# Condition rows of a two-block transformer: kept in memory and loaded on all partitions, instead of TensorE products and copies out of PSUM

## The edit

`row_pe` and `row_act` are gone. At the end of the second feed-forward of each layer of the first block, TensorE transposes the layer's 48 columns of `mods` in one instruction, ScalarE copies them to `mod_rows`, and GpSimd's queue stores them in DRAM (`rows_kept`). Each of the twelve rows is then loaded from there with `partition_broadcast`, 512 KB in sh, sc or gt, as soon as its tile's last reader is done. `norm_pe` now claims its banks, since bank 3 is used by the transpose.

```diff
+ROWS_TURN = FF_TURNS - 1
...
+        mod_rows = sb("mod_rows", [ROWS, P])
+        rows_kept = nc.dram_tensor("rows_kept", (DEPTH, 6 * D), F32).ap()
...
                 turn(j)
+                if j == ROWS_TURN and f in (1, 3):
+                    yield from rows_pe(f // 2)
...
-        def row_pe(l, row, where):
+        def rows_pe(l):
 
             pe.wait_ge(*(yield const_v, ("mods", l)))
-            for half, b in enumerate(where):
-                yield from claim(b)
-                for m in range(4):
-                    at = l * ROWS + row * KT + 4 * half + m
-                    last = pe.matmul(banks[b][:, m * P:(m + 1) * P], mods[:, at:at + 1].broadcast_to([P, P]), ident[:, :],
-                                     start=True, stop=True)
-                last.then_inc(*mod_p.did(("row", l, row, half)))
-                taken[b] = mod_a, ("row", l, row, half)
+            yield from claim(3)
+            pe.transpose(banks[3][0:ROWS, 0:P], mods[:, l * ROWS:(l + 1) * ROWS], ident[:, :]).then_inc(*const_p.did(("rows", l)))
+            taken[3] = const_a, ("rows", l)
...
         def second_block_pe(l):
-            yield from row_pe(l, SHIFT, (0, 1))
-            yield from row_pe(l, SCALE, (2, 3))
...
-            yield from row_pe(l, GATE, (1, 2))
...
-            yield from row_pe(l, 3 + SHIFT, (2, 3))
-            yield from row_pe(l, 3 + SCALE, (4, 5))
...
-            yield from row_pe(l, 3 + GATE, (6, 7))
...
                 act.activation(ht_hi[:, :, :], bank_rows(2), ACT.Copy).then_inc(ht_hi_made, 1)
+                if j == ROWS_TURN and f in (1, 3):
+                    act.wait_ge(*(yield const_p, ("rows", f // 2)))
+                    act.activation(mod_rows[:, :], banks[3][0:ROWS, 0:P], ACT.Copy).then_inc(*const_a.did(("rows", f // 2)))
...
+        def load_row(dst, l, row, loaded):
+            load(dst[:, :], rows_kept[l, row * D:(row + 1) * D].partition_broadcast(P), loaded)
+
+        def store_rows(l):
+            pool.wait_ge(*(yield const_a, ("rows", l)))
+            pool.dma_start(rows_kept[l].rearrange("(r n) -> r n", n=P), mod_rows[:, :]).then_inc(rows_stored, 16)
...
                 load_ln(l, 2)
+                yield from store_rows(l)
+            pool.wait_ge(rows_stored, 16 * DEPTH)
+            load_row(sc, 0, SCALE, sc_loaded)
+            load_row(sh, 0, SHIFT, sh_loaded)
+            load_row(gt, 0, GATE, gt_loaded)
...
                     pool.wait_ge(*(yield mod_v, (("m", l), "x", 1)))
+                    load_row(gt, l, GATE, gt_loaded)
...
+                pool.wait_ge(*(yield mod_v, ("h", l, 1)))
+                load_row(sc, l, 3 + SCALE, sc_loaded)
+                load_row(sh, l, 3 + SHIFT, sh_loaded)
                 yield from gla_joins_pool(l)
+                pool.wait_ge(*(yield mod_v, (("f", l), "x", 1)))
+                load_row(gt, l, 3 + GATE, gt_loaded)
+                if l < DEPTH - 1:
+                    pool.wait_ge(*(yield mod_v, ("h_f", l, 1)))
+                    load_row(sc, l + 1, SCALE, sc_loaded)
+                    load_row(sh, l + 1, SHIFT, sh_loaded)
```

More of the change, by code:

```diff
@@ L335, in build @@
         gain_loaded, gla_loaded = sem("gain_loaded"), sem("gla_loaded")
+        rows_stored, sh_loaded, sc_loaded, gt_loaded = (sem(f"{a}") for a in ("rows_stored", "sh_loaded", "sc_loaded", "gt_loaded"))
         hi_made, lo_made, unit_used = sem("hi_made"), sem("lo_made"), sem("unit_used")
@@ L350, in build @@
         norm_v, norm_a, norm_p = signal("norm_v"), signal("norm_a"), signal("norm_p")
-        const_v, const_a = signal("const_v"), signal("const_a")
+        const_v, const_a, const_p = signal("const_v"), signal("const_a"), signal("const_p")
         evac_a = signal("evac_a")
@@ L363, in build @@
         out_made, scattered, summed = sem("out_made"), sem("scattered"), sem("summed")
-        def row_bank(row):
-            return (0, 2, 1, 2, 4, 6)[row]
         stream, first = unit_plan(w)
@@ L504, in norm_pe @@
             for half in range(2):
+                yield from claim(pair[half])
                 pe.wait_ge(*(yield norm_v, (key, "x", tile, half)))
@@ L1012, in bank_rows, with feed_forward_act @@
             return banks[b][:, :].rearrange("p (m t) -> p m t", t=SEQ)
-        def feed_forward_act(n0, at0, chains=()):
+        def feed_forward_act(f, chains=()):
+            n0, at0 = first["ffn", f], f * FF_TURNS
             for j in range(FF_TURNS):
@@ L1166, in rms_act @@
             act.activation(mine, mine, ACT.Sqrt).then_inc(*mod_a.did((key, "root", tile)))
[L1168 to L1175, removed]
         def gla_decay_act(l):
@@ L1223, in second_block_act @@
                                          ("hi_h", l, tile, half))
-            yield from row_act(l, GATE, gt)
             n = first["tail", l]
@@ L1260, in second_block_act @@
             split_hi(n + 15)
-            yield from row_act(l, 3 + SHIFT, sh, (mod_v, ("h", l, 1)))
-            yield from row_act(l, 3 + SCALE, sc)
             ready_the_root()
@@ L1270, in second_block_act @@
                 yield from turned_hi(mod_a, (mod_p, ("turned_f", l, 1, half)), 4 * half, 1, 4 + half, ("hi_f", l, 1, half))
-            yield from row_act(l, 3 + GATE, gt)
         def router_act():
@@ L1322, in scalar_engine @@
                     act.activation(c_row[:, :], c_row[:, :], ACT.Silu).then_inc(*const_a.did("c"))
-                yield from feed_forward_act(first["ffn", 2 * l], 2 * l * FF_TURNS, [constants_act()] if l == 0 else [])
+                yield from feed_forward_act(2 * l, [constants_act()] if l == 0 else [])
                 ready_the_root()
@@ L1327, in scalar_engine @@
                 yield from mixer_1_act(l)
-                yield from feed_forward_act(first["ffn", 2 * l + 1], (2 * l + 1) * FF_TURNS)
+                yield from feed_forward_act(2 * l + 1)
                 if l < DEPTH - 1:
@@ L1333, in scalar_engine @@
             ready_the_root()
-            yield from row_act(0, SHIFT, sh)
-            yield from row_act(0, SCALE, sc)
             key = ("c", DEPTH - 1)
@@ L1345, in scalar_engine @@
                 if l % 2 == 0:
-                    yield from feed_forward_act(first["ffn", 4], 4 * FF_TURNS)
+                    yield from feed_forward_act(4)
                     ready_the_root()
-                    yield from row_act(l + 1, SHIFT, sh, (mod_v, ("h_f", l, 1)))
-                    yield from row_act(l + 1, SCALE, sc)
                     for tile in range(TILES):
@@ L1677, in rms_dve, with modulated @@
             dve.reciprocal(mine, mine).then_inc(*mod_v.did())
-        def modulated(tile, rows, done):
-            for row in rows if tile == 0 else ():
-                dve.wait_ge(*(yield mod_a, row))
+        def modulated(tile, loaded, done):
+            dve.wait_ge(sh_loaded, 16 * loaded)
+            dve.wait_ge(sc_loaded, 16 * loaded)
             dve.wait_ge(*mod_v.last())
@@ L1686, in modulated, with add_gated @@
             dve.tensor_tensor(y[:, tile, :], y[:, tile, :], sh[:, :], ALU.add).then_inc(*mod_v.did(done))
-        def add_gated(tile, b, done_of, done):
+        def add_gated(tile, b, done_of, loaded, done):
+            dve.wait_ge(gt_loaded, 16 * loaded)
             for half in range(2):
@@ L1807, in second_block_dve @@
                 yield from add_gated(tile, (0, 6)[tile], lambda half: given((unit_used, n + 13 + 2 * half)) if tile else
-                                     named(mod_p, ("out", l, half)), (("f", l), "x", tile))
+                                     named(mod_p, ("out", l, half)), 2 * l + 1, (("f", l), "x", tile))
                 yield from rms_dve(("f", l), tile)
-                yield from modulated(tile, [("row", l, 3 + i, half) for i in (SHIFT, SCALE) for half in range(2)],
-                                     ("h_f", l, tile))
+                modulated(tile, 2 * l + 2, ("h_f", l, tile))
                 if tile == 0:
@@ L1928, in vector_engine @@
             key = ("c", l)
-            rows = [("row", 0, i, half) for i in (SHIFT, SCALE) for half in range(2)]
             for tile in range(TILES):
@@ L1939, in vector_engine @@
                 yield from rms_dve(("m", 0), tile)
-                yield from modulated(tile, rows, ("h", 0, tile))
+                modulated(tile, 1, ("h", 0, tile))
             dve.wait_ge(*(yield mod_a, "router"))
@@ L1947, in vector_engine @@
                     yield from feed_forward_dve(4)
-                    rows = [("row", l + 1, i, half) for i in (SHIFT, SCALE) for half in range(2)]
                     for tile in range(TILES):
-                        yield from add_gated(tile, 4 + 2 * tile, lambda half: given(ff_done(4, tile, half)), (("m", l + 1), "x", tile))
+                        yield from add_gated(tile, 4 + 2 * tile, lambda half: given(ff_done(4, tile, half)), 2 * l + 2,
+                                             (("m", l + 1), "x", tile))
                     for tile in range(TILES):
```

(4 more changed lines are left out.)

## What the kernel has to compute

```python
def modulate(h, shift, scale):
    return h * (1.0 + scale) + shift

def second_block(x, c, ...):                       # x: (1, 256, 1024), c: (1, 1024)
    c_act = jax.nn.silu(c)
    for layer in range(2):
        mod = c_act @ ada_w[layer] + ada_b[layer]  # 6144 values, one set for all tokens
        sh_m, sc_m, gt_m, sh_f, sc_f, gt_f = [m[:, None, :] for m in jnp.split(mod, 6, axis=-1)]
        h = modulate(rms_norm(x, norm_mix_g[layer]), sh_m, sc_m)
        x = x + gt_m * hybrid_mixer(h, ...)
        h = modulate(rms_norm(x, norm_ffn_g[layer]), sh_f, sc_f)
        f = swiglu_2(h, ...) if layer == 0 else moe_swiglu(h, ...)   # dense, then 8 experts
        x = x + gt_f * f
    return rms_norm(x, final_g)
```

## Where the time went without the edit

| what | before |
|---|---|
| time, median of 3 runs | 2579.18 us (2578.51 to 2581.46) |
| the profiled execution's own time | 2584.06 us |
| its span | 2582.8 us |
| PE busy | 2402.0 us (93%) |
| DVE busy | 1869.2 us (72%) |
| ACT busy | 1423.2 us (55%) |
| DMA of the weight queue, share of 16 engines | 62.0% |
| chain that ended last, by engine | PE 72%, DVE 15%, ACT 7%, DMA 4%, issue 2% |
| chain that ended last, line 683 (the products of row_pe) | 1% |

### One profiled run, no edit

One profiled execution on the slowest core, in us unless ns is written; L12 is line 12 of the kernel. 1 busy time (PEld: TensorE's weight loads), 2 busy tenths in 40 slices (PEclk: granted clock), 3 DMA queues, 4 the chain that ended last, 5 costly groups with the idle time before them and its releaser, 6 DMA issues.

```text
span 2582.8 us, 28361 instructions
## 1 busy us (share of the span) xinstructions
PE 2402.0 (93%) x11606; PEld 1998.4 (77%) x11606; DVE 1869.2 (72%) x1850; ACT 1423.2 (55%) x1440; POOL 88.0 (3%) x100
## 2 busy tenths in 40 slices
PE   7998998998998998899798998969999999999997
PEld 6887776886886886788686888868787787787875
DVE  6766756676666665676675446669889898898987
ACT  5444653433443662434464435547777777777775
POOL 0000400000000210000100001000000000000000
PEclk9999998998999999899899999979999999999999
DMA  8754335665664443765234553339898898888994
GB/s 355 289 215 156 131 131 218 268 263 195 268 263 148 168 138 123 277 276 219 95 130 163 194 182 125 120 131 339 325 340 323 318 346 318 328 326 324 338 327 182
DMA packets 82977, 605.17 MB, mean 234 GB/s; under 512 B 9344, under 2 KB 9504, under 8 KB 13072
## 3 DMA queue, kind: packets, MB, share of 16 engines
q1 hardware_dynamic: 79488, 591.50, 62.0%
q0 software_dynamic: 3344, 11.58, 1.4%
HBM read 602.00 MB, written 1.05 MB: 233 GB/s over the span
## 4 chain that ended last, share of the span: by engine, by line
PE 72%; DVE 15%; ACT 7%; DMA 4%; issue 2%; POOL 0%; SPq 0%; DVEq 0%; ACTq 0%; POOLq 0%
PE bank L420 22%; PE bank L422 22%; PE bank L421 22%; DVE w_lo L1367 6%; ACT w_hi L1006 4%; DMA raw<-in_moe_up 3%; PE bank L893 1%; PE bank L467 1%; PE bank L541 1%; PE bank L500 1%; PE bank L683 1%; DVE xt_lo L1417 1%; ACT y L1310 1%; PE bank L867 1%; DVE hidden L1891 0%
## 5 line engine op out<-in xcount | busy, mean ns | idle before, releaser
L1367 DVE TENSOR_TENSOR w_lo<-raw,w_hi 128x2048 fp32r<-128x2048 f32 x515 | 1177.7, 2294 | 375.4 <-ACT w_hi L1006 373.0
L1006 ACT ACTIVATE w_hi<-raw 128x2048 fp32r<-128x2048 f32 x515 | 981.2, 1912 | 259.5 <-PE bank L422 233.8
L420 PE MATMUL bank<-w_hi,xt_hi 128*128 128x512 f32 x1744 | 700.4, 402 | 40.3 <-DVE w_lo L1367 33.4
L421 PE MATMUL bank<-w_lo,xt_hi 128*128 128x512 f32 x1744 | 687.1, 394 | 0.0
L422 PE MATMUL bank<-w_hi,xt_lo 128*128 128x512 f32 x1744 | 686.7, 394 | 0.0
L420 PEld LDWEIGHTS bank<-w_hi,xt_hi 128*128 128x128 f32 x1744 | 333.4, 191 | 109.5 <-issue 39.7
L422 PEld LDWEIGHTS bank<-w_hi,xt_lo 128*128 128x128 f32 x1744 | 332.1, 190 | 72.0
L421 PEld LDWEIGHTS bank<-w_lo,xt_hi 128*128 128x128 f32 x1744 | 333.0, 191 | 65.5
L420 PE MATMUL bank<-w_hi,ht_hi 128*128 128x512 f32 x792 | 309.2, 390 | 18.9 <-DVE ht_lo L1898 11.4
L422 PE MATMUL bank<-w_hi,ht_lo 128*128 128x512 f32 x792 | 308.7, 390 | 0.0
L421 PE MATMUL bank<-w_lo,ht_hi 128*128 128x512 f32 x792 | 308.2, 389 | 0.0
(11 more groups left out here) (323 smaller groups left out, 2385.3 us busy)
## 6 DMA issues: line engine op xcount, KB each, us to landing
raw<-in_moe_up SPq DMA_DIRECT2D x176, 1024.0 KB, 6.7
raw<-in_ffn_up SPq DMA_DIRECT2D x88, 1024.0 KB, 8.3
raw<-in_moe_down SPq DMA_DIRECT2D x88, 1024.0 KB, 6.9
raw<-in_mix_in SPq DMA_DIRECT2D x60, 1024.0 KB, 4.9
ada_w<-in_ada SPq DMA_DIRECT2D x32, 1536.0 KB, 6.4
raw<-in_ffn_down SPq DMA_DIRECT2D x44, 1024.0 KB, 6.3
raw<-in_dense_up SPq DMA_DIRECT2D x22, 1024.0 KB, 4.9
raw<-in_mix_out SPq DMA_DIRECT2D x16, 1024.0 KB, 4.9
```

The costliest lines, as they stand in the source:

```text
L420: pe.matmul(dst, hi_l, hi_r, start=start, stop=False, skip_group_check=skip)
L421: pe.matmul(dst, hi_l, lo_r, start=False, stop=False, skip_group_check=skip)
L1006: act.activation(hi_unit(n), raw_unit(n), ACT.Copy).then_inc(hi_made, 1)
L1367: dve.tensor_tensor(lo_unit(n), raw_unit(n), hi_unit(n).bitcast(F32), ALU.subtract).then_inc(lo_made, 1)
```

## Forecast, written ahead of the run

Most of the span was taken as bound by TensorE or the weight stream, untouched there. 7.5 us gross plus 0.4 us, minus 3 us given back to the clock, made 4.9 us less: 2574.3 us, between 2570.5 and 2579.5.

## Measured

The edit hardly moved the run time (-0.25%).

The changed kernel takes 2576.61 us (median of 20 runs, 2572.64 to 2580.27) against 2583.18 us before (20 runs, 2578.51 to 2585.76): ratio 0.9975, 95% interval 0.9969 to 0.9980. By the medians it is 6.6 us faster, 0.25%.

What follows compares the result with a forecast made beforehand.

Steps and rivals of the forecast that it cites:

- The root at the start: Second block's start: VectorE idles 3.69 us for a square root behind four ScalarE row copies; 3.0 us go.
- the sum of squares ahead of layer 1: Ahead of layer 1: VectorE idles 2.79 us for a sum of squares behind the same copies; 2.7 us go.
- The gate row's products on the chain in layer 0's feed-forward: Layer 0's feed-forward: 16 row products stand on the chain itself; 1.8 us go.
- The gate products behind the first transposes: Behind the first transposes: gate rows run at the lower clock and warm it; only 0.4 us won for both.
- The clock behind the mixer's gates: Output products of both layers: after about 4.7 us idle TensorE's clock falls; up to 2 us each, weighted 3 us back.
- The loads land in time: Row loads on GpSimd's queue should land in time; the first pair is tight, about 10 us from turn to use.
- The experts are not touched: The change acts only between about 1231 and 1700 us; no gain or loss was counted elsewhere.

Runs made afterwards that it cites:

- the second profile: The kernel before, unchanged, run once more for one more profile: 2585.54 us.
- 8 half products: Changed kernel with the wait behind the mixer's gates filled in each layer by 8 unread products of 256 columns: 2585.91 us, ratio 1.0009.
- 4 wide ones: Changed kernel with the wait behind the mixer's gates filled in each layer by 4 unread products of 512 columns: 2575.55 us, ratio 0.9971.

## Afterwards

### Why the prediction was right, and where it was not

Forecast were 2574.3 us and 4.9 us less than the 2579.18 us known then; measured are 2576.61 us and 6.6 us less, against 2583.18 us for the kernel before in its 20 runs. The direction holds, and the time lies within 2570.5 to 2579.5 us. The main cause of what the change itself won is the one that was named: four row copies on ScalarE stood ahead of a square root at the start of the second block, and four ahead of a sum of squares before its second layer. With the two rows' products and copies put back at these places alone, and the other eight rows loaded, both waits of VectorE came back (3.57 and 2.83 us) and the kernel took 2584.64 us, ratio 1.0004 to before: the gain was gone. With all products left on TensorE and only the copies gone, the two stretches were 3.28 and 2.87 us shorter than before, and the kernel took 2578.68 us against 2584.24 us. Below, a stretch is the time between the same two VectorE instructions, set against the profile of before. Step by step:

- *The root at the start, 3.0 us, and the sum of squares ahead of layer 1, 2.7 us.* Right: 3.26 and 2.88 us. The root itself was put at 0.45 us and left a wait of 0.27 us.
- *The gate row's products on the chain in layer 0's feed-forward, 1.8 us.* Right as a mechanism (they are 8 products, recorded as 16): the stretch is 1.98 to 2.23 us shorter in four other kernels without them, and 1.28 us in the changed profile, where the lower clock took part of it.
- *The gate products behind the first transposes, a gain of 0.4 us for both layers.* This step failed, and in sign. The forecast had seen that these products run at the lower clock and warm it for the work behind them, but booked a gain. In the kernel before they ran while the granted clock was 0.51 (1255 to 1258 us), and the products with weights behind them ran at 1.00. Without them those start at 1254.92 us instead of 1258.41 us (2.4 us of that had been won ahead), at 0.50, and the clock over 1258 to 1262 us is 0.90: the stretches are 0.62 and 1.50 us longer, 2.1 us lost where 0.4 us were to be won. In four other kernels without them they are 0.47 to 0.65 and 1.02 to 1.27 us longer; with the products kept, unread, they were not (-0.06 and -0.25 us).
- *The clock behind the mixer's gates, 3 us given back.* Right as a mechanism, too small for this profile. TensorE was to idle about 4.7 us there and idled 1.50 and 2.79 us; the cost was 1.60 us in layer 0 and 3.24 us in layer 1, where the clock read 0.66 and 0.51 in windows that had read 1.00. With that wait filled by unread products both losses were gone. It is not the same in every execution: with the mixer's shift and scale put back, TensorE had idles of 1.50 and 2.78 us at that place of layer 0 and no loss, and lost 3.2 us in layer 1. And the profiled execution of the changed kernel has the lowest mean clock of its 20, 0.961 against a median of 0.9645. The Trainium skill, in TensorE: Matmul & The Clock Gate, Part 1, says that the number of products that run cold varies between runs of one kernel; by that rule one weighs such a cost rather than counts it. The mean clocks of the changed kernel's 20 executions, 0.961 to 0.967, agree with it.
- *The loads land in time.* Right. The first scale row landed at 1233.5 us and was read at 1238.2 us; nothing waited for a row. The store took 2.6 us and the three loads 4.3, 6.8 and 8.4 us beside the weight stream, so the margin was 4.7 us for scale and 2.9 us for shift.
- *The experts are not touched.* Their code isn't, but that their time would stay was assumed, and it failed. From the fourth feed-forward to the first expert the changed profile had won 0.5 us net. It won 3.0 us within the first expert, where before TensorE stood 1.15 us (1.67 us in the second profile) without a releaser behind a branch and then ran at a clock of 0.57; the changed kernel did neither. A further 3.1 us came in the rest of the experts; there the two profiles of before differ by 1.5 us themselves, and by 1.7 us the other way behind the last turn. ScalarE waited 19.8 and 15.9 us for weights there in the two profiles of before, 11.3 us in that of the changed kernel.

In the pair of profiles the change won 7.4 us ahead of the experts and gave 7.0 us back. So that the sum came near is in good part luck, two errors against each other: 7.0 us of clock given back where 3 were forecast, and 6 us gained in code that the change doesn't touch. How much of the 6.6 us in the times is owed to each is open: the profiles are single executions, and a kernel that filled the wait behind the gates with 4 unread products per layer won 6.2 us more than the changed kernel up to the first expert in its profile, yet is only 1 us faster in the times (2575.55 us). The kernel with both waits put back is 6.6 us slower than the changed one in the experts as well, so its lost gain doesn't settle the shares either.

### What to carry to other kernels

Look for small work in front of a step on which other engines wait, on an engine that runs its program in order: twelve rows were cheap in busy time (24 copies of 0.6 us on ScalarE, 15 us of products on TensorE), but the copies that held the path were the eight ahead of a root and a sum of squares. Work taken out of a wait of TensorE gave nothing here and cost up to 3.2 us of clock in what followed, so take it out only where it stands on the chain. And on a program with branches compare the sequencer's own stands ("issue" on PE) before a difference of some microseconds is put down to the change: it may come from code that was not edited.

### What the runs showed of the hardware

- Behind a branch into long unrolled code TensorE stood 1.15 to 5.77 us with no releaser, at a group of transposes or just behind it, eight times in the eight profiles: twice with the wait filled by 8 half products, never with 4 wide ones, once in each of the others (in the changed kernel 1.43 us, in the seventh expert). Which kernel stands where changed with a few instructions: two kernels that differ in 8 products are 10.4 us apart in the times, though such stands need not be all of it. The Trainium skill, in Runtime: NRT & Kernel Launch, Instruction fetch mechanics, says that a taken branch whose target isn't at hand forces a fetch of its page before execution goes on. The traces fit that. The stands lie behind such branches; the instruction queue moved 1.80 MB in 110 packets of 16 KB in the kernel before; and each of the eight stands ends 1.2 to 2.1 us after such a packet landed (that of 5.77 us ends at 1831.94 us, its packet landed at 1830.5 us), where a moment picked at random in the experts lies so behind a packet in 5 or 6 of 100 cases. No trace names the fetch as the releaser.
- Such a stand can cost twice. Behind the 5.77 us stand the next product took 0.78 us instead of 0.47, and behind one of 1.15 us the clock was 0.57 over 4 us.
- After an idle of 2.79 us, with one of 1.50 us six microseconds ahead of it, the clock fell 1.5 us into the next products (one every 0.23 us, then every 0.43). In another kernel's profile nearly the same two idles, 1.50 and 2.78 us, left it at 1.00.
